# Moving the sample group's index work between the dense blocks, its pick into the attention, and rebuilding how the attention negates and spreads its maxima

## The chip, the cores and the metric

The kernel runs on one core of one Trainium2 chip. The metric is the device time of one launch in microseconds; shorter is better. The core has a matrix engine (TensorE, "PE" in the profile, with its weight loads listed apart as "PEld"), a vector engine (VectorE, DVE), an activation engine (ScalarE, ACT), a general engine (GpSimd, POOL), and an engine that here only issues transfers (SyncE, SP). Each engine runs its own instructions strictly in the order in which the program lists them; they meet only at semaphores.

## What is computed

The reference is one inference step of one decoder layer for two groups that share weights: a prompt of 1024 tokens, and a sample group of 8 sequences with one new token each and 1024 cached tokens in pages of 128. The branch that the change touches is the sparse attention: an indexer scores every earlier token, the 256 best are kept, and a softmax attention runs over those alone.

```python
def sparse_attend(q, iq, iw, k, v, ik, q_pos, k_pos, topk):
    isc = jax.nn.relu(jnp.einsum('bthd,bsd->bths', iq, ik).astype(jnp.float32) * IDX_DIM ** -0.5)
    isc = jnp.einsum('bths,bth->bts', isc, iw.astype(jnp.float32))
    isc = jnp.where(admissible[None], isc, -jnp.inf)
    top_val, top_idx = lax.top_k(isc, topk)
    ...
    s = jnp.einsum('bthgd,btjhd->bthgj', qg, kg).astype(jnp.float32) * HEAD_DIM ** -0.5
    p = jax.nn.softmax(jnp.where(valid[:, :, None, None, :], s, -jnp.inf), axis=-1)
    o = jnp.einsum('bthgj,btjhd->bthgd', p.astype(vg.dtype), vg)
```

There are 16 query heads of width 64 over 4 key heads, 8 index heads of width 64, and a second branch (a Mamba-2 state-space scan). Around the two stand a projection in, gates, a projection out and an MLP.

## The kernel before

**Order of the stages.** One program goes through: conditioning and the first norm; 58 dense blocks of the input projection (0 to 9, then a stage that transposes keys and computes the prompt's index scores, then 10 to 57); the state-space scan; the prompt's attention; the sample group's attention; the sample group's state step; the output projection and the MLP.

**Dense blocks.** `pe_blocks` is a hardware loop on PE over pairs of blocks; each block is 72 matmuls (`products`, line 231) on a pair of weight buffers that SP loads (`load_pair`) and POOL splits in a high and a low part (line 214). ACT takes each block's result out. In blocks 10 to 57 DVE first turns the queries (`rope`), then picks the top 256 of each row of the prompt's index scores: `pick` (line 831) runs 32 rounds, each a MAX8 (line 835, the eight largest of a row) and a MATCH_REPLACE8 (line 836, mark them). The last 16 blocks feed a short convolution on DVE (lines 821 to 825) and ACT (lines 681 to 691); after them PE makes small transposes at line 566.

**The prompt's attention.** It has 32 steps i = (t, j, u): t = 0 to 7 is a tile of 128 queries, j and u choose four of its heads; a step goes over t + 1 chunks of 128 keys. For each head `a` of a step PE computes all the scores once (`head`, line 1259, into two PSUM buffers used in turn, so that it waits for the maximum two heads earlier), and DVE finds each query's maximum (`top`, line 1356). Then DVE negates the four maxima of the step (`tops`, line 1366), PE turns them with one matmul of 512 columns against four identities (`turn`, line 1265), and DVE multiplies by a mask `own4` so that each head's row stands in its own columns, and writes them as extra rows of the query operand (`rows_of_tops`, line 1373). With this the second computation of the scores (`score`, lines 1278 to 1282), chunk by chunk, comes out with the maximum already subtracted; ACT takes Exp (line 1332) and PE multiplies with the values (`values`, line 1292). `AHEAD = 2` says by how many steps heads, tops and turn run ahead of score and values: in chunk 0 and the next chunks of step i, PE's order holds the heads of step i + 2, and behind its last chunk the turn of step i + 2.

When a step's values are done ACT takes them out (`taken(i - 1)`, lines 1325 and 1326, behind the Exp of the second chunk of step i). After each second step DVE divides (`finish`, lines 1379 and 1380: a reciprocal and a product, behind the third head of a step), and POOL multiplies by the branch's gate and adds to the sum M (`gate`, lines 1229 and 1231). POOL's order of one t is: `queries(t + 1)` (lines 1206, 1213, 1216: copies and low parts of the next tile's queries), gate(2t), gate(2t + 1). So the queries of t + 1 stand behind gate(2t - 1), which needs finish(2t - 1), which DVE does in step 4t. The first head of a tile, head(4t + 4, 0), waits for those queries (semaphore AT["q"], line 1250).

**The sample stage** begins when the last gate of the attention is done (AT["mul"]). Before that, SP has loaded the 64 pages of cached index keys. PE transposes them page by page (line 1459), ACT copies (lines 1542, 1543), PE accumulates index scores (line 1518) and applies head weights (line 1468); ACT copies the 8 rows of 1025 scores to `sP` (line 1547); DVE picks 256 in 32 rounds (lines 835, 836) and makes the mask (line 839). Meanwhile the pages of keys go through the same engines: loads issued by SP and ACT (lines 1429, 1430), transposes (line 1479), copies (lines 1551 to 1554), scores (line 1527). Then the mask joins the scores (line 1486), and softmax and values follow.

Of the kernel before, what the change touches and what calls it, by code (L numbers as in the profile page):

```python
# [17 lines left out]
F32 = mybir.dt.float32  # L18
# [30 lines left out]
K_ALL = K_END + 4 * P  # L49
# [27 lines left out]
def program(nc, x_prompt, x_sample, cache_k, cache_v, cache_idx_k, state_conv, state_ssm, page_table,  # L77
# [5 lines left out]
    with ExitStack() as ctx:  # L83
# [39 lines left out]
        iqs = sb("iqs", [64, 8, NB])  # L123
# [152 lines left out]
        with ExitStack() as A:  # L276
# [6 lines left out]
            m8 = sb("m8", [P, 8], F32, A)  # L283
            rows, rowb = iqT[0:96, 0, 0:P], iqT[0:64, 0, P:2 * P]
# [8 lines left out]
        with ExitStack() as Bs:  # L293
            gates = sb("gates", [P, 2, KT, NB], F32, Bs)
# [22 lines left out]
            with ExitStack() as B2:  # L317
# [3 lines left out]
                topc = sb("topc", [P, 2, P], F32R, B2)  # L321
                id4b = sb("id4b", [P, 4 * P], BF16, B2)
                id4r = sb("id4r", [P, 4 * P], F32R, B2)
                qt1 = sb("qt1", [P, 2, KT, P], F32, B2)
                k_lo = [k_lo0, sb("k_lo1", [P, 2, T], F32R, B2)]
# [4 lines left out]
                rs = [region[:, 2 * KT * P + 12 * P:2 * KT * P + 16 * P], cst[:, K_SIN:K_SIN + 4 * P]]  # L330
                own4 = region[:, 2 * KT * P + 16 * P:2 * KT * P + 20 * P]
                on = cst[:, K_COS:K_COS + 8 * P].rearrange("p (s c) -> p s c", s=2)
                mx = scT[:, 0:6].rearrange("p m c -> p (m c)")[:, 0:P]
            with ExitStack() as B3:
# [5 lines left out]
                iqz = sb("iqz", [64, NB * 64 + 72], F32, B3)  # L340
                bwt = sb("bwt", [8, 64], F32, B3)[:]
                m8b = sb("m8b", [P, 8], F32, B3)
                bwz = sb("bwz", [64, 8], F32, B3)
                sS, sP = sb("sS", [P, L], F32, B3)[:], sb("sP", [P, L], F32, B3)[:]
# [12 lines left out]
        with ExitStack() as C:  # L357
# [3 lines left out]
            zero = sb("zero", [P, P], F32, C)[:]  # L361
# [4 lines left out]
            sb("room", [P, REGION + TT + off(NT) // 2 + 2 * KT * NB - (KT * TT + TT + 2 * KT * NB + P + 4 * P + 3 * 16 + 2 * TT + D)], F32, C)  # L366
# [4 lines left out]
            d_lo = sb("d_lo", [P, 2, 2, P], F32R, C)  # L371
        x2T = M
# [50 lines left out]
        def sp_phase_a(sp):  # L423
# [46 lines left out]
            for n in range(len(PAIRS)):  # L470
                if n < 2:
                    sp.wait_ge(s_ada, N_ADA - 1 + n)
                else:
                    sp.wait_ge(s_split, 2 * n - 2)
                load_pair(sp, n)

# [17 lines left out]
        def pe_phase_a(pe):  # L494
# [64 lines left out]
            pe_blocks(pe, 10, B_OUT - 10)  # L559
# [13 lines left out]
        def act_phase_a(act, link):  # L573
# [89 lines left out]

            for b in range(18, 42):
# [7 lines left out]
                prev = ((d_z[b - 18] if b < 26 else d_g[b - 26]), O[:, s, 3:3 + TT])  # L672
            act.wait_ge(s_ev, 42)
# [10 lines left out]
            for m in range(16):  # L684
# [8 lines left out]
                if m:  # L693
                    conv_out(m - 1)
            conv_out(15)
# [15 lines left out]
        def dve_phase_a(dve, link):  # L711
# [33 lines left out]
            for h in range(8):  # L745
                link(dve.tensor_copy(iqs[:, h], iqT[64 * (h % 2):64 * (h % 2) + 64, h // 2, T:TT]))
# [57 lines left out]
            for b in range(10, 18):  # L804
# [6 lines left out]
                dve.tensor_copy(qs[:, b - 10], O[:, b % 2, 3 + T:3 + TT]).then_inc(s_qs, 1)  # L811
            for t in range(2, NT - 1):
                pick(dve, link, isc[:, off(t):off(t + 1)], m8[:], 0, ROUNDS, mb[:, off(t):off(t + 1)])
# [17 lines left out]
        def pick(dve, link, row, m8, r0, r1, out):  # L831


            for _ in range(r0, r1):
# [300 lines left out]
        AHEAD = 2  # L1135
        s_q = [sem("s_q0"), sem("s_q1")]
        s_ga, s_own = s_natd, sem("s_own")
        AT = {n: sem("att_" + n) for n in ("kh", "kl", "q", "q0", "s", "m", "top", "turn", "hm", "st", "e", "o", "r", "f", "g", "mul")}
# [9 lines left out]
        def sp_att(sp):  # L1148
            q3, g3 = d_q.rearrange("m p t -> p m t"), d_g.rearrange("m p t -> p m t")
            for t in range(NT):  # L1150
                if t == 0:
                    sp.wait_ge(s_sel, 1)
                elif t == 1:
                    sp.wait_ge(SD["done"], NT)
                    sp.wait_ge(s_out, 64)
                    sp.dma_start(own4, consts[:, K_END:K_ALL]).then_inc(s_own, 16)
# [7 lines left out]
                if t >= 2:  # L1164
                    sp.wait_ge(AT["mul"], 2 * (t - 1))
                if t:
# [76 lines left out]
        def pe_att(pe):  # L1243
# [3 lines left out]
            def head(i, a):  # L1247
# [7 lines left out]
                if a == 1 and i:  # L1255
# [6 lines left out]
            def turn(i):  # L1262

                pe.wait_ge(AT["top"], i + 1)
                pe.matmul(pj[:, 1, 0], topc[:, i % 2], id4r[:], start=True, stop=True).then_inc(AT["turn"], 1)

            def score(c):
# [13 lines left out]
                if barred:  # L1281
                    ins = pe.matmul(o, mb[:, off(t) + x * P:off(t) + x * P + P], id4b[:], start=False, stop=True)  # L1282
# [11 lines left out]
            for i in range(AHEAD):  # L1294
                for a in range(4):
                    head(i, a)
                turn(i)
            score(0)
            for c, (i, x) in enumerate(CHUNKS):
                n = STEPS[i][0] + 1  # L1300
                if c + 1 < len(CHUNKS):
                    score(c + 1)
                if i + AHEAD < N_STEPS:
# [4 lines left out]
                if i + AHEAD < N_STEPS and x == n - 1:  # L1308
                    turn(i + AHEAD)

        def act_att(act, link):
# [15 lines left out]

            for c, (i, x) in enumerate(CHUNKS):
# [8 lines left out]
        def dve_att(dve, link):  # L1337
# [3 lines left out]
            link(dve.tensor_copy(id4r[:].rearrange("p (a q) -> p a q", a=4), ident.unsqueeze(1).broadcast_to([P, 4, P])))  # L1341
            link(dve.tensor_copy(id4b[:].rearrange("p (a q) -> p a q", a=4), ident.unsqueeze(1).broadcast_to([P, 4, P])))
# [6 lines left out]
            def top(i, a):  # L1349

                t, j, u = STEPS[i]
                n, w = 4 * i + a, P * (t + 1)
                dve.wait_ge(AT["s"], n + 1)
                if n:
                    dve.wait_ge(AT["m"], n)
                dve.tensor_tensor_reduce(out=pjf[n % 2][:, 0:w], in0=pjf[n % 2][:, 0:w], in1=mb[:, off(t):off(t + 1)], scale=1.0,
# [731 lines left out]
```

## Time and profile before

| what | us |
|---|---|
| median of three timed runs | 2792.66 (2787.22 to 2798.78) |
| the profiled execution | 2795.84 |
| its span | 2794.0 |

The profile's page gives PE busy 2383.9 us (85% of the span), DVE 1557.5 (56%), POOL 903.7 (32%), ACT 516.3 (18%); the granted clock has a mean of 0.91. The times of the stages, read off the timeline, are:

| stage | from | to |
|---|---|---|
| dense blocks 10 to 57 | 421 | 967 |
| last convolutions and the scan | 967 | 1227 |
| prompt's attention | 1227 | 1589 |
| sample stage: index part | 1589 | 1647 |
| sample stage: pick, softmax, values | 1648 | 1780 |
| sample's state step | 1780 | 1853 |
| projection out, MLP | 1853 | 2794 |

To read the rows below: a time is in microseconds from the start of the span. An engine's timeline gives the start and length of an instruction (or of several alike, "x8"), and in square brackets how long the engine was idle before it and on whose signal it went on. PEclk is the granted TensorE clock as a share of its full 2.4 GHz. The chain of waits follows the work that ended last back from the end of the program.

### The profile page before, as it was taken

The page shows a single profiled execution, that of the slowest core. Times are in us where ns is not written, and L with a number is a line of the kernel's source. Part 1 is how long each engine was busy: PE and PEld are TensorE (multiplying, and loading weights), DVE is VectorE, ACT ScalarE, POOL GpSimd, SP SyncE. Part 2 cuts the span into 40 slices and gives each one's busy share as a digit, 9 for nine tenths or more (in the row PEclk, how much of TensorE's full clock was granted, in tenths as well). Part 3 has the DMA queues.
Part 4 walks back from the last instruction along what each step waited for, and adds up shares of the span by engine and source line. Part 5 has one row for each costly group of instructions (what it writes and reads, how often), then busy time and mean ns, then how long its engine had stood idle before and what let it go on. Part 6 is the DMA issues. An engine that isn't in the chain of part 4 may idle for free.

```text
span 2794.0 us, 33986 instructions
## 1 busy us (share of the span) xinstructions
PE 2383.9 (85%) x12940; PEld 2026.3 (73%) x12940; DVE 1557.5 (56%) x2183; ACT 516.3 (18%) x702; POOL 903.7 (32%) x713
## 2 busy tenths in 40 slices
PE   6979799999999857756799786659699999999997
PEld 4449649999999856643455443359599999999997
DVE  1055354799999957776666337441734343434435
ACT  3011141110023332222334311100210010101011
POOL 0033103333333143443231100343435454454542
PEclk8999769999999979878999867769899999999998
DMA  6641201222222132332121122451011101010101
GB/s 212 206 142 36 64 0 61 91 95 94 91 91 97 53 102 61 91 70 45 23 46 25 46 76 76 139 161 51 5 46 45 45 30 60 30 60 30 51 24 76
DMA packets 226715, 198.87 MB, mean 71 GB/s; under 512 B 24331, under 2 KB 211851, under 8 KB 226492
## 3 DMA queue, kind: packets, MB, share of 16 engines
q1 hardware_dynamic: 196186, 152.65, 19.4%
q10 hardware_dynamic: 30454, 45.31, 4.5%
q8 instruction: 36, 0.59, 0.1%
q14 instruction: 39, 0.32, 0.0%
HBM read 156.92 MB, written 41.13 MB: 71 GB/s over the span
## 4 chain that ended last, share of the span: by engine, by line
PE 18%; issue 16%; POOL 9%; DVE 8%; ACT 1%; ACTq 1%; POOLq 0%; DMA 0%; DVEq 0%
PE pj L231 7%; POOL d_hi L1827 3%; PE px L1292 3%; POOL d_lo L1828 3%; POOL whi L1827 2%; DVE sP L836 1%; DVE m8b L835 1%; PE pj L1499 1%; PE pj L1259 1%; PE pj L1279 1%; PE pj L1282 1%; PE pj L1278 1%; PE pj L1518 1%; DVE OC L403 1%; PE pj L386 1%
## 5 line engine op out<-in xcount | busy, mean ns | idle before, releaser
L231 PE MATMUL pj<-act_hi,whi 128*128 128x344 f32 x1344 | 431.4, 321 | 3.7 <-POOL wlo L214 2.4
L231 PE MATMUL pj<-act_hi,wlo 128*128 128x344 f32 x1344 | 430.5, 320 | 0.0
L231 PE MATMUL pj<-act_lo,whi 128*128 128x344 f32 x1344 | 430.2, 320 | 0.0
L206 POOL CAST whi<-raw 128x512 fp32r<-128x512 f32 (+2 forms) x108 | 75.8, 726 | 747.9 <-PE pj L231 572.9
L231 PE MATMUL pj<-ahi,whi 128*128 128x344 f32 x912 | 295.3, 324 | 20.0 <-POOL wlo L1828 17.4
L231 PE MATMUL pj<-ahi,wlo 128*128 128x344 f32 x912 | 293.0, 321 | 0.0
L231 PE MATMUL pj<-alo,whi 128*128 128x344 f32 x912 | 292.5, 321 | 0.0
L231 PE MATMUL pj<-u_hi,d_hi 128*128 128x344 f32 x768 | 247.0, 322 | 22.5 <-DVE tmp L1926 20.0
L231 PEld LDWEIGHTS pj<-act_hi,whi 128*128 128x128 f32 x1344 | 253.8, 189 | 4.8 <-issue 4.8
L231 PEld LDWEIGHTS pj<-act_hi,wlo 128*128 128x128 f32 x1344 | 253.7, 189 | 0.0
L231 PEld LDWEIGHTS pj<-act_lo,whi 128*128 128x128 f32 x1344 | 253.4, 189 | 0.0
L1924 DVE SCALAR_TENSOR_TENSOR M<-pj,modT,M 128x688 f32<-128x688 f32 x136 | 126.6, 931 | 225.1 <-PE pj L231 225.1
L231 PE MATMUL pj<-u_lo,d_hi 128*128 128x344 f32 x768 | 245.9, 320 | 0.0
L231 PE MATMUL pj<-u_hi,d_lo 128*128 128x344 f32 x768 | 245.4, 319 | 0.0
L1827 POOL TENSOR_TENSOR d_hi<-raw,zero 128x256 fp32r<-128x256 f32 x128 | 106.0, 828 | 379.7 <-PE pj L231 374.7
L1952 DVE TENSOR_TENSOR OC<-OC 128x1032 f32<-128x1032 f32 x32 | 53.3, 1667 | 305.3 <-ACT OC L1904 305.3
L231 PEld LDWEIGHTS pj<-ahi,whi 128*128 128x128 f32 x912 | 172.9, 190 | 24.3 <-issue 20.4
L214 POOL TENSOR_TENSOR wlo<-raw,whi 128x512 fp32r<-128x512 f32 (+2 forms) x108 | 173.8, 1625 | 5.3
L835 DVE MAX8 m<-region 128x8 f32<-128x384 f32 (+5 forms) x192 | 171.7, 894 | 6.0
L231 PEld LDWEIGHTS pj<-alo,whi 128*128 128x128 f32 x912 | 173.1, 190 | 0.0
L231 PEld LDWEIGHTS pj<-ahi,wlo 128*128 128x128 f32 x912 | 172.6, 189 | 0.0
L836 DVE MATCH_REPLACE8 region<-m,region 128x384 f32<-128x384 f32 (+5 forms) x192 | 168.2, 876 | 0.0
(357 smaller groups left out, 4421.7 us busy)
## 6 DMA issues: line engine op xcount, KB each, us to landing
raw<-in_w_ada SPq DMA_DIRECT2D x24, 1024.0 KB, 5.3
raw<-in_w_in SPq DMA_DIRECT2D x40, 512.0 KB, 5.1
raw<-in_w_up SPq DMA_DIRECT2D x16, 1024.0 KB, 5.4
raw<-in_w_down SPq DMA_DIRECT2D x16, 1024.0 KB, 4.9
scr_g<-O ACTq DMA_DIRECT2D x16, 516.0 KB, 2.6
scr_c<-E ACTq DMA_DIRECT2D x16, 516.0 KB, 2.6
raw<-in_w_in SPq DMA_DIRECT2D x8, 1024.0 KB, 5.3
xb<-scr_c SPq DMA_DIRECT2D x8, 1024.0 KB, 6.3
```

What stands on the lines that cost most here:

```text
L206: ins = pool.tensor_copy(whi[:, hs, 0:kt, c0:c1], a)
L214: ins = pool.tensor_tensor(wlo[:, hs, 0:kt, c0:c1], a, whi[:, hs, 0:kt, c0:c1].bitcast(F32), ALU.subtract)
L231: ins = pe.matmul(pj[:, hs, n, 0:W3], w[:, hs, k], a[:, k, c], start=(k == 0 and m == 0), stop=(k == kt - 1 and m == 2))
L386: ins = pe.matmul(pj[:, 1, c, 0:W3], ones, sq[:, k % 2, c * W3:(c + 1) * W3], start=(k == 0), stop=(k == KT - 1))
L403: dve.tensor_scalar(d[:, 0:T], d[:, 0:T], aff[:, k, 8:9], modT[:, sh * 8 + k, 8:9], ALU.mult, ALU.add).then_inc(s_h, 1)
L835: link(dve.max(m8, row))
L836: link(dve.match_replace(row, m8, row, PICKED))
L1292: pe.matmul(px[:, i % 2], vn[:, x, at:at + P], PT[:, c % 3], start=(x == 0), stop=(x == t)).then_inc(AT["o"], 1)
L1827: link(pool.tensor_tensor(hi, src, zero.unsqueeze(1).broadcast_to([P, src.shape[1], P]), ALU.add))
L1828: pool.tensor_tensor(lo, src, hi.bitcast(F32), ALU.subtract).then_inc(s_split, 1)
L1924: dve.scalar_tensor_tensor(a, prod[m % 2][:, 0:2], g, a, ALU.mult, ALU.add)
L1952: dve.tensor_tensor(OC[:, b], OC[:, b], OC[:, b], ALU.mult).then_inc(s_sq2, 1)
```

## The change

1. **Sample index part.** The page loads, transposes, copies and matmuls of the sample group's index scores leave the sample stage. SP issues the loads of one sequence's eight pages behind each weight pair 12 to 19; PE's loop over blocks 10 to 57 is cut into nine loops (18, 4, 4, 4, 2, 2, 2, 2 and 10 blocks), with the transposes (two sequences at a time, four groups of eight) and matmuls between them; ACT's copies stand between its evacuations; DVE builds the operands `iqz` and `bwt` ahead of its picks.
2. **Sample pick.** The 32 rounds on `sP` leave the sample stage and stand at the end of DVE's attention steps: one round in each of steps 12 to 19, two in each of steps 20 to 31.
3. **Negated maxima.** `top` computes -(score + mask) with a minimum, and writes it straight into `topc`, in a layout with one 128-column tile for each head. Line 1366's operation and semaphore go. `turn` is four matmuls of 128 columns, one for each head, that need no mask behind them; `own4` and its load go.
4. **Rows copied by ACT.** `rows_of_tops` is an ACT copy behind the Exp of a step's second chunk (for the step two ahead), no longer DVE's product.
5. **AHEAD = 3.** Heads and tops run three steps ahead; `turn(i + 2)` now stands in chunk 0 of step i, ahead of the heads of step i + 3.
6. **Key pages of sequences 0 and 1** are loaded during the attention: four each by SP at t = 4 and 5, and four each by ACT at steps 16 and 20. The others keep their order, with the slots renumbered. A few small buffers change places.

```diff
+                if 12 <= n < 12 + NB:
+                    if n == 12:
+                        sp.wait_ge(s_pt, 16)
+                        sp.wait_ge(SA["iqz"], 1)
+                    index_pages(sp, n - 12)
...
-            pe_blocks(pe, 10, B_OUT - 10)
+            pe_blocks(pe, 10, 18)
+            for q in range(4):
+                pe.wait_ge(s_pg[q % 2], 256 * (q // 2 + 1))
+                if q:
+                    pe.wait_ge(SA["ik"], 3 * q)
+                for k in range(8):
+                    ins = pe.transpose(pxf[:, k * P:k * P + P], iqT[:, q, k * P:k * P + P], ident)
+                ins.then_inc(SA["it"], 1)
+                pe_blocks(pe, 28 + 4 * q, 4 if q < 3 else 2)
...
+                for q in range(4):
+                    ins = pe.matmul(px[0:64, c], iqz[:, q], iqT[:, q, c * 512:c * 512 + 512], start=(q == 0), stop=(q == 3))
...
-            for h in range(8):
-                link(dve.tensor_copy(iqs[:, h], iqT[64 * (h % 2):64 * (h % 2) + 64, h // 2, T:TT]))
...
+            link(dve.memset(ROT[:, 0:4 * 64], 0.0))
+            for h in range(8):
+                for u in range(2):
+                    at = 8 * u + h
+                    link(dve.tensor_copy(ROT[half(u), at:at + 241:80], iqT[half(h % 2), h // 2, T + u:TT:2]))
...
-        AHEAD = 2
+        AHEAD = 3
...
+        def turned_at(i):
+            return 1 if STEPS[min(i + 1, N_STEPS - 1)][0] <= 3 else 0
+        def rounds_before(i):
+            return min(ROUNDS, max(0, i - 12) + max(0, i - 20))
...
             def turn(i):
-                pe.wait_ge(AT["top"], i + 1)
-                pe.matmul(pj[:, 1, 0], topc[:, i % 2], id4r[:], start=True, stop=True).then_inc(AT["turn"], 1)
+                pe.wait_ge(AT["m"], 4 * i + 4)
+                if i:
+                    pe.wait_ge(AT["hm"], i)
+                for a in range(4):
+                    ins = pe.matmul(pj[:, 1, turned_at(i), a * P:a * P + P], topc[:, i % 2, a], idr[:], start=True, stop=True)
+                ins.then_inc(AT["turn"], 1)
...
                 if c + 1 < len(CHUNKS):
                     score(c + 1)
+                if x == 0 and i + 2 < N_STEPS:
+                    turn(i + 2)
                 if i + AHEAD < N_STEPS:
                     for a in range(4):
                         if a * min(n, 4) // 4 == x:
                             head(i + AHEAD, a)
                 values(c)
-                if i + AHEAD < N_STEPS and x == n - 1:
-                    turn(i + AHEAD)
...
+            def rows_of_tops(i):
+                t, j, u = STEPS[i]
+                p = half(1 - u)
+                act.wait_ge(AT["turn"], i + 1)
+                act.activation(q_hm[p, t % 2, u, 4 * j:4 * j + 4].rearrange("p m t -> p (m t)"), pj[p, 1, turned_at(i)], ACT.Copy
+                               ).then_inc(AT["hm"], 1)
...
+                if i in (16, 20) and x == 0:
+                    page_loads(act, range(4, 8), (i // 4 - 4,))
                 act.wait_ge(AT["st"], c + 1)
...
+                if c and CHUNKS[c - 1][1] == 0 and CHUNKS[c - 1][0] + 2 < N_STEPS:
+                    rows_of_tops(CHUNKS[c - 1][0] + 2)
...
+                dve.tensor_tensor_reduce(out=pjf[n % 2][:, 0:w], in0=pjf[n % 2][:, 0:w], in1=mb[:, off(t):off(t + 1)], scale=-1.0,
+                                         scalar=3.0e38, op0=ALU.add, op1=ALU.min, accum_out=topc[:, i % 2, a, at:at + 1]).then_inc(AT["m"], 1)
...
-                if i + AHEAD < N_STEPS:
-                    tops(i + AHEAD)
-                    rows_of_tops(i + AHEAD)
+                r = rounds_before(i)
+                pick(dve, link, sP, m8b, r, rounds_before(i + 1), sP)
...
-            dve.wait_ge(SA["scc"], 1)
-            pick(dve, link, sP[0:8], m8b[0:8], 0, ROUNDS, sP[0:8])
-            dve.sem_inc(SA["pick"], 1)
```

## Rows read from the trace of the kernel before

**Rows 1.** Chain of waits around the sample stage (start us, us, what).

```profile
1587.87 1.27 POOL M L1231
...
1648.17 1.23 DVE m8b L835
...
1730.19 0.69 DVE sP L839
...
1730.98 4.01 PE pj L1486 x6
```

**Rows 2.** Timeline of ACT and PE, sample keys (start, length, operation, [idle before]).

```profile
1590.16 7.78 ACTq L1430 DMA_DIRECT2D pg<-in_cache_k  x8
...
1657.07 1.94 PE L1479 MATMUL px<-cst,pg 128*128 128x128 f32 x8 [5.59 <-ACT kTb L1552]
...
1675.72 3.94 PE L1527 MATMUL pj<-kTb,qz 128*128 128x512 f32 x12
...
1699.14 1.07 PE L1479 MATMUL px<-cst,raw 128*128 128x128 f32 x8 [0.87 <-ACT kTb L1552]
...
1715.42 5.70 PE L1527 MATMUL pj<-kTb,qz 128*128 128x512 f32 x12 [2.83 <-ACT kTb L1554]
```

**Rows 3.** Windows per t: length, busy PE PEld DVE ACT POOL, PEclk, DMA.

```profile
1246.22:1303.57 57.35, 35.62 (x93) 18.82 (x93) 35.52 (x80) 15.44 (x26) 18.81 (x13) 0.77 0.14 28
1303.57:1340.41 36.84, 27.73 (x82) 14.30 (x81) 24.02 (x46) 11.89 (x20) 13.75 (x9) 0.91 0.22 43
1340.41:1383.21 42.80, 34.43 (x108) 18.23 (x107) 26.02 (x44) 14.28 (x24) 13.76 (x9) 0.92 0.18 38
1383.21:1429.03 45.82, 40.69 (x139) 21.99 (x138) 30.20 (x47) 16.68 (x29) 13.76 (x9) 0.96 0.18 35
1429.03:1475.17 46.14, 44.85 (x157) 24.59 (x156) 30.80 (x44) 19.06 (x33) 13.80 (x9) 1.00 0.16 35
1475.17:1526.63 51.46, 51.46 (x177) 28.41 (x176) 31.77 (x44) 21.44 (x36) 13.80 (x9) 1.00 0.12 28
1526.63:1581.00 54.37, 54.37 (x178) 27.95 (x176) 20.64 (x25) 23.72 (x40) 5.12 (x4) 1.00 0.10 23
```

**Rows 4.** Timeline of POOL in the attention: the low parts of the queries.

```profile
1285.31 4.77 POOL L1216 TENSOR_TENSOR q_hl<-region,q_hl 64x1024 fp32r<-64x1024 f32 x2
...
1320.49 4.79 POOL L1216 TENSOR_TENSOR q_hl<-qt,q_hl 64x1024 fp32r<-64x1024 f32 x2
...
1446.93 4.81 POOL L1216 TENSOR_TENSOR q_hl<-region,q_hl 64x1024 fp32r<-64x1024 f32 x2
...
1493.38 4.79 POOL L1216 TENSOR_TENSOR q_hl<-qt,q_hl 64x1024 fp32r<-64x1024 f32 x2
```

**Rows 5.** Waits in the attention (us, times, longest), and PE's timeline.

```profile
PE pj L1265 <- DVE topc L1366: 40.6, 20, 5.0
...
1290.13 0.62 PE L1259 MATMUL pj<-whi,q_hl 128*128 128x384 f32 x2 [1.20 <-POOL q_hl L1216]
```

**Rows 6.** Timeline of DVE and POOL at the start of t=5.

```profile
1435.85 3.35 DVE L1379 RECIPROCAL cst<-cst 128x512 f32<-128x512 f32 x1
...
1440.06 1.27 POOL L1229 TENSOR_TENSOR cst<-cst,ga 128x512 f32<-128x512 f32 x1 [20.26 <-issue]
```

**Rows 7.** Timeline of DVE and ACT, and PE's waits, in the dense blocks.

```profile
309.20 1.56 DVE L746 COPY iqs<-iqT 64x8 f32<-64x8 f32 x8
...
967.99 1.21 ACT L691 ACTIVATE E<-pj,par,taps 128x1032 f32<-128x1032 f32 x1
...
976.48 0.23 DVE L821 SCALAR_TENSOR_TENSOR E<-scT,taps,E 128x8 f32<-128x8 f32 x1
...
PE pj L566 <- DVE scT L825: 14.3, 1, 14.3
```

**Rows 8.** Busy windows in the attention's first steps (columns as in 3).

```profile
1258.90:1264.00 5.10, 0.36 (x2) 0.11 (x1) 4.87 (x5) 1.18 (x2) 1.38 (x2) 0.79 0.00 0
1264.00:1271.00 7.00, 5.70 (x11) 3.26 (x12) 2.91 (x11) 0.60 (x1) 1.15 (x1) 0.50 0.00 0
```

More of the change, by code:

```diff
@@ L558, in pe_phase_a @@
             pe.wait_ge(s_ir, len(IDX))
-            pe_blocks(pe, 10, B_OUT - 10)
+            pe_blocks(pe, 10, 18)
[3 more added lines that the diff above has]
+                    pe.wait_ge(SA["ik"], 3 * q)
+                for k in range(8):
+                    ins = pe.transpose(pxf[:, k * P:k * P + P], iqT[:, q, k * P:k * P + P], ident)
+                ins.then_inc(SA["it"], 1)
+                pe_blocks(pe, 28 + 4 * q, 4 if q < 3 else 2)
+            pe.wait_ge(SA["ik"], 12)
+            pe.transpose(px[0:64, 1, 0:8], bwt, ident[0:8, 0:8])
+            for q in range(4):
+                ins = pe.matmul(px[0:64, 0, 0:1], iqz[:, q], iqT[:, q, T:L], start=(q == 0), stop=(q == 3))
+            ins.then_inc(SA["it"], 1)
+            pe_blocks(pe, 42, 2)
+            pe.wait_ge(SA["ik"], 14)
+            pe.matmul(px[0:8, 0, 0:1], bwz, iqT[0:64, 0, T:L], start=True, stop=True).then_inc(SA["it"], 1)
+            pe_blocks(pe, 44, 2)
+            pe.wait_ge(SA["ik"], 15)
+            for c in range(2):
+                for q in range(4):
+                    ins = pe.matmul(px[0:64, c], iqz[:, q], iqT[:, q, c * 512:c * 512 + 512], start=(q == 0), stop=(q == 3))
+            ins.then_inc(SA["it"], 1)
+            pe_blocks(pe, 46, 2)
+            pe.wait_ge(SA["ik"], 16)
+            for c in range(2):
+                ins = pe.matmul(px[0:8, c], bwz, iqT[0:64, 0, c * 512:c * 512 + 512], start=True, stop=True)
+            ins.then_inc(SA["it"], 1)
+            pe_blocks(pe, 48, B_OUT - 48)
             pe.wait_ge(s_ev, B_OUT)
@@ L662, in act_phase_a, with sample_keys @@
             act.wait_ge(s_qs, 8)
+            def sample_keys(q):
+                act.wait_ge(SA["it"], q + 1)
+                act.activation(iqT[:, q, 0:T], pxf, ACT.Copy).then_inc(SA["ik"], 1)
+                for u in range(2):
+                    at = T + 2 * q + u
+                    act.activation(iqT[half(u), q, T:L], ikT[half(u), at:at + 1], ACT.Copy).then_inc(SA["ik"], 1)
             for b in range(18, 42):
@@ L1165, in sp_att @@
                     sp.wait_ge(AT["mul"], 2 * (t - 1))
+                if t in (4, 5):
+                    if t == 4:
+                        sp.wait_ge(s_pt, 16)
+                    page_loads(sp, range(0, 4), (t - 4,))
                 if t:
@@ L1254, in head @@
                     pe.wait_ge(AT["m"], n - 1)
-                if a == 1 and i:
+                if a == 1 and t > 3:
                     pe.wait_ge(AT["hm"], i)
@@ L1281, in score @@
                 if barred:
-                    ins = pe.matmul(o, mb[:, off(t) + x * P:off(t) + x * P + P], id4b[:], start=False, stop=True)
+                    ins = pe.matmul(o, mb[:, off(t) + x * P:off(t) + x * P + P], id4b, start=False, stop=True)
                 ins.then_inc(AT["st"], 1)
@@ L1296, in pe_att @@
                     head(i, a)
-                turn(i)
+                if i < 2:
+                    turn(i)
             score(0)
@@ L1433, in sp_smp @@
         def sp_smp(sp):
-            sp.wait_ge(s_pt, 16)
-            for half in range(2):
-                with sp.Fori(0, NB // 2) as i:
-                    for k in range(8):
-                        v = sp.value_load(pgt[0:1, bass.ds(i * 8 + (half * 32 + k), 1)], min_val=0, max_val=n_phys - 1)
-                        sp.dma_start(idx_pages[:, bass.ds(i * 8 + (half * 32 + k), 1)],
-                                     cache_idx_k[0, bass.ds(v, 1)].rearrange("a s d -> s a d")).then_inc(s_pg[half], 16)
             sp.wait_ge(AT["mul"], 2 * NT)
@@ L1569, in dve_smp @@
             link(dve.memset(qzf, 0.0))
-            link(dve.memset(iqzf, 0.0))
             for j in range(2):
```

160 lines of the change are left out of this document (60 added, 100 removed).

## The prediction, made before the changed kernel was run

> **What bounds the kernel now.** I read the list of busy times first, then the chain of waits, then windows by stage, because each part of the change touches another stage. The list (in the table above) has PE busy for 85% of the span, so an edit pays only where PE is idle. The chain shows one such place at once: from the last gate of the attention (POOL, ended 1589.14) it goes through ACT's loads, PE's small index matmuls and then only DVE's rounds until the mask meets the scores on PE at 1730.98 [rows 1]. In those 141.8 us PE waits for an index part of 59 us and for 32 rounds of (1730.19 - 1648.17)/32 = 2.56 us each.
>
> The windows by t show the attention, cut at the first Exp of each t [rows 3]. In t = 2 to 5 PE works 27.7 of 36.8, 34.4 of 42.8, 40.7 of 45.8 and 44.9 of 46.1 us; in t = 6 and 7 it is never idle. The list of waits says where the idle time is: 20 waits, 40.6 us in all, of the turn for DVE's negated maxima, and only small ones for POOL's queries, as the 1.20 us before a head at 1290.13 [rows 5]. The reader should see from that last row that the queries now arrive almost exactly when they are first asked for: at no profit, and with nothing to spare.
>
> **Sample stage: -64 us.** The change takes away the index part and puts the rounds into the attention. What is then late next is the key part, which now runs beside the rounds. It starts when PE transposes the first key pages. The first two sequences' pages are there already; ACT issues eight loads for the next two, 7.78 us [rows 2], then four more (half of that, 3.9), before its first copy; this begins about 0.5 + 0.5 + 7.8 + 3.9 = 12.7 us after the last gate, and I allow 13.6 until the second sequence's transposes. Now those stand at 1657.07, and the last of the eight sequences' scores ends at 1715.42 + 5.70 = 1721.12 [rows 2]: 64.0 us, a pace set by ACT's issues and copies that the change doesn't touch. So the mask meets the scores after 77.6 us in place of 141.8: a gain of 64 (60 to 68). The rounds cost nothing here if they are through by then. They are: the last two stand in step 31, whose tops are none.
>
> **Dense blocks: +6.5 us.** PE gets four groups of eight transposes, 1.07 to 1.94 us a group [rows 2], taken at 1.0 = 4.0 because the clock is up there; eight matmuls of 512 columns and fp32 (12 of which four are narrow take 3.94 [rows 2], so 0.86 each) = 6.9, two more = 1.7, and about 0.9 for the narrow ones: 13.5 us. They lie on PE's path, which is full in those blocks, but PE is not what ends the stage: ACT is through with the last block at 969.20 and DVE takes it up at 976.48, 7.3 us later, and PE then waits 14.3 us for DVE at line 566 [rows 7]. So of the 13.5 the first 7.3 are covered by DVE's lateness: +6.2. DVE itself gets 16 copies, a memset and a product, and loses eight copies of 1.56/8 = 0.2 us [rows 7]: about +2 net for the copies and 0.6 for the others, at most 3.8 if all lies in its way. The larger counts; I take +6.5. For the eight more loop entries and the waits before the inserted pieces the trace has no row; ACT's copies are behind two blocks of PE work and so covered, an entry is bounded by nothing and by the 0.2 us of one instruction; the range is 4 to 10. SP's 64 small loads stand ahead of weight pairs 13 to 20; each pair has two blocks (22 us) of time, and 64 issues at the 0.97 of one of ACT's [rows 2] are 7.8 a pair: hidden, but up to 8 if one pair is late.
>
> **Attention: +62 us.** Three edits give something back. Line 1366 and its semaphore (the 40.6 us of waits) and line 1373 leave DVE; ACT's copy of 64 rows is no longer and stands in an engine with room (19 of 46 us in t = 5 [rows 3]). The turn is four matmuls instead of one with the same number of columns and three more weight loads: eight pairs of load and small matmul take 1.07 to 1.94 [rows 2], so four take 0.54 to 0.97, against one matmul now: -0.2 to +0.6 a step, and I take +0.6 as it is no longer ready early.
>
> The step that decides is AHEAD = 3. The first head of tile t + 1 needs POOL's queries(t + 1). These stand behind gate(2t - 1) on POOL, that behind finish(2t - 1) on DVE, and this behind the values of the last step of t - 1, which are taken in step 4t. Nothing of that chain is changed. In t = 5 it reads: first Exp 1429.03 [rows 3], reciprocal 1435.85 to 1439.20, gate from 1440.06 [rows 6], low parts of the queries done at 1446.93 + 4.81 = 1451.74 [rows 4]: 22.7 us after the tile began. In the six tiles the queries come 23.2 (first, reckoned in its own tile), 21.7, 22.8, 23.4, 22.7 and 23.0 us after its start (four of the six ends stand in [rows 4]). With two steps of lookahead the head is asked for in step 4t + 2, after two steps of 9 to 13 us: just in time. With three it is asked for in step 4t + 1, chunk 0, one step earlier. PE takes its instructions in order: behind the waiting head stand the values and scores of step 4t + 1, hence ACT's Exps and the rest of the tile.
>
> So each tile becomes its wait D until the queries, unchanged, plus three whole steps, where now two follow. Up to now the part behind D is 13.5, 15.1, 20.0, 22.4, 23.4 and 28.5 us for t = 1 to 6 (window minus D; t = 0 and 1 as one window, D = 43.9). A step without waits is a quarter of PE's busy time of the tile plus 0.6 for the turn [rows 3]: 5.1 (an eighth of the first window), 7.5, 9.2, 10.8, 11.8, 13.5. Three of them are 15.2, 22.6, 27.6, 32.3, 35.4, 40.4. What PE did of step 4t + 1 before it stopped (one score, one turn, about 2 us) is offset by the heads behind the wait, which alternate with DVE's maxima. The differences are 1.7, 7.5, 7.6, 9.9, 12.0 and 11.9: +50.6. The saving of the removed waits is in this already, since steps are counted at PE's busy time. ACT's eight loads at steps 16 and 20 are 3.9 us each ahead of the first Exp, at the head of the chain to the queries: 0 to 7.8, I take 3.9. In t = 7 PE is full: 0. DVE's rounds fall in its idle time: in t = 5 it works 30.8/4 = 7.7 us a step, less 1.3, plus two rounds 5.1 = 11.5 beside PE's 11.8; 0 to 8 in all if one stands ahead of each reciprocal, I take 0.
>
> The clock adds to this. After a stretch of 5.1 us in which PE did 0.36, the next 7 us were granted 0.50, the lower of its two levels (1.2 and 2.4 GHz) [rows 8]; in t = 5 and 6 the clock is 1.00. Six new waits of some 10 us will each be followed by such a stretch. A stretch of 7 us at half costs up to 3.5 if all of it is matmul; part of it lies beside DVE's alternation; I take 1.3 each, 8 in all, with 0 to 30 as bounds. Attention: 50.6 + 3.9 + 8 = +62.5 (45 to 85).
>
> The Trainium skill (TensorE: Matmul & The Clock Gate, Part 1, "What's actually happening") says that the default state is throttled and activity releases the throttle. The rows above agree for the stretch after the idle one. By that rule, at each of the six waits the clock would go down, which is the dearer rival below rather than my 8.
>
> **Sum.** -64 + 6.5 + 62.5 = +5. The profiled execution, 2795.84 with 2794.0 of span, lies 3.2 above the median of the three runs; the sum on the median is 2792.66 + 5 = 2797.7, 2798 rounded (2801 for an execution like the profiled one).
>
> **The rivals.** *The wait for the queries is hidden* (faster). If D shrinks, the loss does. The chain from the tile's start has 6.8 us until the reciprocal, of which two Exps and two copies on ACT need some 3.3 (19.06/33 = 0.58 each [rows 3], and PE's pace between them); DVE, free of lines 1366 and 1373, could start 3.5 earlier. Six tiles: -21, giving 2777. If the wait didn't bind at all, the tiles would be PE's busy time plus 2.4: 30.1, 36.8, 43.1, 47.2, 53.9, 54.4 with the first 57.4 as now, 323 in place of 335: -12, and 2792.66 - 64 + 6.5 - 12 = 2723. For it speaks only that PE's bound is near in t = 6; against it D, which is twice a step.
>
> *PE stays at the lower clock after each wait* (slower). Place: the first 10 us behind each of the six waits. Price: 5 us each, 30 rather than 8: 2820. It decides for slower from 2.8 us a wait (17 in all), where the sum passes 2806.6. For it: the 0.50 of [rows 8]; against it: the heads and scores behind the wait come densely in t = 4 to 6.
>
> *The rounds are not hidden* (the change doesn't do what it says). DVE at 11.5 of 11.8 us a step in t = 5 has nothing to spare; a round that is left over or stands in the way costs 2.56. Four of them: 2808.
>
> **How the numbers follow.** Forecast, 0.42 (2782 to 2812 by the bounds of its terms); wait partly hidden, 0.18 (2777); fully, 0.10 (2723); lower clock, 0.22 (2820); rounds in the way, 0.08 (2808). I give 2798. The range 2752 to 2828 leaves out the fully hidden wait and a tenth of the rest. A difference of 0.5% (14 us: below 2778.7 or above 2806.6) is about what a measurement of this kernel can tell from none. Faster: 0.10, two thirds of 0.18, and 0.06 of the forecast's edge = 0.28. Slower: 0.22, half of 0.08, 0.03 of the edge = 0.29. Within: 0.43.
>
> **What would show it.** Right: PE waits of 6 to 12 us for POOL's q_hl before a head in each of t = 1 to 6, no wait for topc; the tiles t = 2 to 6 at 44, 50, 56, 58, 63 us; from the last gate to the mask's matmul 78 us, with no MAX8 behind the gate; DVE's line 825 and PE's 566 six us later. Wrong: q_hl done within 15 us of a tile's start, or tiles at PE's busy time; a clock of 0.50 long behind each wait; MAX8 behind the last gate.

## The result and the profile after

The changed kernel takes 2775.82 us (median of 5 runs, 2768.45 to 2777.88) against 2792.66 before: a ratio of 0.9927, 95% interval 0.9910 to 0.9943. It is faster by 0.7%, where I had forecast 2798 and called "within 0.5%" the likeliest. The time lies inside the range (2752 to 2828), close to the rival "wait partly hidden" (2777).

Cut into stages by the timelines, the two profiled executions (span 2794.0 and 2774.0) and a second one of each kernel (spans 2785.8 and 2773.3) give, in microseconds:

| stage | before | again | after | again | forecast | measured |
|---|---|---|---|---|---|---|
| start to the end of the prompt's index scores | 420.0 | 413.0 | 412.6 | 412.1 | 0 | varies |
| to the small transposes behind the dense blocks | 561.1 | 559.6 | 567.8 | 567.8 | +6.5 | +6.6 |
| to the attention's first Exp | 265.1 | 264.3 | 265.8 | 265.8 | 0 | +0.7 |
| attention, first Exp to last gate | 342.9 | 342.9 | 389.0 | 389.0 | +62.5 | +46.1 |
| last gate to the softmax's maximum | 145.9 | 145.9 | 80.1 | 80.3 | -64 | -65.8 |
| the rest | 1059.0 | 1060.2 | 1058.8 | 1058.4 | 0 | -0.1 |

The changes of the last column are those of the first pair and sum to -12.5. In the second pair the dense blocks' row is +8.2 and the next one +1.5; these two rows move by 1.5 and 0.8 us between the two executions of the kernel before. The first row moves by 7 us between them, and the change takes only eight copies of 0.2 us on DVE (line 746) out of that stage, so it is left out of the account.

The sample stage, from the chain of waits of the changed kernel (start us, us, what), beside [rows 1]:

```profile
1633.82 1.27 POOL M L1309
...
1648.32 1.03 ACT kTb L1582
...
1707.41 5.70 PE pj L1570 x12
1713.11 2.04 PE pj L1536 x6
1715.17 1.24 DVE scol L1608
```

There is no DVE round behind the last gate any more: from 1635.09 to the mask's matmul at 1713.11 are 78.0 us, forecast 77.6. That matmul itself takes 2.04 in place of the 4.01 of [rows 1].

The attention, from the list of PE's waits of the changed kernel (us in total, times, longest), beside [rows 5]:

```profile
PE pj L1337 <- POOL q_hl L1294: 59.6, 6, 10.6
...
PE pj L1346 <- DVE topc L1455: 20.3, 10, 3.4
```

The six waits of a head (line 1337) for the next tile's queries are there, 8.4 to 10.6 us each, and the turn's waits (line 1346) are halved, not gone. The busy windows by t, columns as in [rows 3]:

```profile
1246.09:1302.84 56.75, 34.12 (x118) 21.10 (x118) 25.66 (x66) 19.86 (x35) 17.68 (x12) 0.77 0.13 28
1302.84:1345.07 42.23, 27.98 (x94) 15.91 (x93) 19.16 (x38) 14.28 (x25) 13.70 (x9) 0.80 0.19 38
1345.07:1397.93 52.86, 38.14 (x136) 21.59 (x134) 30.62 (x50) 16.66 (x28) 13.69 (x9) 0.84 0.21 47
1397.93:1452.94 55.01, 42.44 (x148) 23.74 (x148) 33.64 (x49) 18.95 (x32) 13.71 (x9) 0.88 0.21 48
1452.94:1511.20 58.26, 46.41 (x158) 26.24 (x159) 41.84 (x57) 21.10 (x37) 13.74 (x9) 0.91 0.14 30
1511.20:1574.27 63.07, 54.65 (x189) 30.35 (x188) 48.28 (x62) 23.62 (x40) 13.75 (x9) 0.95 0.03 9
1574.27:1635.08 60.81, 52.72 (x175) 26.76 (x173) 39.02 (x42) 25.89 (x44) 7.65 (x6) 0.96 0.00 0
```

In t = 5 PE now works 46.4 of 58.3 us, where it worked 44.9 of 46.1: the tile is longer by almost exactly PE's idle time. The wait in t = 5, from the timelines of POOL and PE:

```profile
1469.67 4.75 POOL L1294 TENSOR_TENSOR q_hl<-region,q_hl 64x1024 fp32r<-64x1024 f32 x2
...
1474.47 1.11 PE L1337 MATMUL pj<-whi,q_hl 128*128 128x512 f32 x2 [9.82 <-POOL q_hl L1294]
```

The queries are done at 1474.42, 21.5 us after the tile began, and PE goes on 0.05 later, after 9.82 us.

The end of the dense blocks, from the timelines of ACT, DVE and PE, beside [rows 7]:

```profile
974.30 1.21 ACT L741 ACTIVATE E<-pj,par,taps 128x1032 f32<-128x1032 f32 x1
...
975.62 0.23 DVE L886 SCALAR_TENSOR_TENSOR E<-scT,taps,E 128x8 f32<-128x8 f32 x1 [1.73 <-ACT E L741]
...
980.31 3.57 PE L603 MATMUL pj<-cst,scT 128*11 128x128 f32 x16 [7.11 <-DVE scT L890]
```

DVE now waits for ACT (1.73 us) where it was 7.3 us behind, and PE's wait for DVE fell from 14.3 to 7.1.

### The profile page after: what moved, and what is told of

It is laid out like the page before. It is cut to its first block and busy times, and to the rows that moved or that the text cites. A ratio compares the mean times of both kernels' runs of the same rounds, so it can differ in the third digit from the quotient of the medians.

```text
span 2774.0 us, 33835 instructions
## 1 busy us (share of the span) xinstructions
PE 2350.9 (85%) x12980; PEld 2023.4 (73%) x12980; DVE 1506.2 (54%) x2125; ACT 529.8 (19%) x733; POOL 901.4 (32%) x713
## 5 line engine op out<-in xcount | busy, mean ns | idle before, releaser
L230 PE MATMUL pj<-u_hi,d_hi 128*128 128x344 f32 x768 | 247.0, 322 | 22.6 <-DVE tmp L1946 20.1
L1972 DVE TENSOR_TENSOR OC<-OC 128x1032 f32<-128x1032 f32 x32 | 53.6, 1676 | 305.0 <-ACT OC L1924 305.0
L230 PEld LDWEIGHTS pj<-ahi,whi 128*128 128x128 f32 x912 | 172.6, 189 | 24.3 <-issue 20.4
L1455 DVE CUSTOM_DVE_ANT_0 pj<-pj,mb 128x128 f32<-128x128 f32 (+7 forms) x128 | 96.6, 771 | 135.4 <-PE pj L1337 134.9
```

The costliest lines, as they stand in the source:

```text
L230: ins = pe.matmul(pj[:, hs, n, 0:W3], w[:, hs, k], a[:, k, c], start=(k == 0 and m == 0), stop=(k == kt - 1 and m == 2))
L1972: dve.tensor_tensor(OC[:, b], OC[:, b], OC[:, b], ALU.mult).then_inc(s_sq2, 1)
```

## The experiments

Theory W: the loss in the attention is the wait for the queries. AHEAD = 3 asks for them one step earlier, while the chain that makes them (values taken, reciprocal, gate, then POOL's copies) ends where it did. The rivals: the loss lies in the lookahead or the new turn itself, or in the rounds and page loads put into the attention. "The attention" is the stretch from its first Exp to the last gate. All ratios are to the kernel before on the same chip.

**Queries ahead of the gate (e1).**

```diff
-            for t in range(NT):
-                if t + 1 < NT:
-                    queries(t + 1)
-                gate(2 * t)
-                gate(2 * t + 1)
+            queries(1)
+            for t in range(NT):
+                gate(2 * t)
+                if t + 2 < NT:
+                    queries(t + 2)
+                gate(2 * t + 1)
```

> The changed kernel with one thing reordered: POOL makes the queries of t + 1 ahead of gate(2t - 1) instead of behind it. Theory W (the 59.6 us of waits of the heads for the queries are what AHEAD = 3 costs, and the chain over finish and gate sets them): the queries come some 11 us after a tile's start instead of 21 to 25, the six waits fall from 59.6 us to under 15, the attention (first Exp to last gate) from 389 to 330 to 345, the run to 2718 to 2735. Rival L (the loss lies in the lookahead itself: heads, turns and rounds crowd PE and DVE, and another wait takes the place): the attention stays above 370, the run above 2755.

Measured: 2713.32 us, ratio 0.9717 (0.9690 to 0.9743). The attention takes 324.0 us. The list of PE's waits has no wait for q_hl left; the largest in the attention is

```profile
PE pj L1347 <- DVE topc L1456: 23.6, 11, 4.3
```

and POOL's timeline around the start of t = 5 (1412.80) shows queries, then gate:

```profile
1411.41 2.13 POOL L1284 CAST q_hm<-region 64x1024 fp32r<-64x1024 f32 x2 [7.62 <-PE px L1375]
1413.60 1.89 POOL L1291 CAST q_hl<-region 128x2048 fp32r<-128x2048 f32 x1
1415.58 4.81 POOL L1294 TENSOR_TENSOR q_hl<-region,q_hl 64x1024 fp32r<-64x1024 f32 x2
1422.67 1.28 POOL L1307 TENSOR_TENSOR cst<-cst,ga 128x512 f32<-128x512 f32 x1 [2.28 <-issue]
```

The queries start when the last values of the old tile are through and end 7.6 us after the new one began; the old tile's gate stands behind them, and nobody on PE waits for it. Theory W holds. Its ranges were too careful: 324.0 lies below the 330 to 345 expected, 2713 below 2718 to 2735, and the attention is 18.9 us shorter than before the change. This version is 62 us faster than the changed kernel and 81 us faster than the one before. Two windows over the whole attention (the changed kernel, then this one) part the 65.0 us between them:

```profile
1246.09:1635.08 388.99, 296.46 (x1013) 165.70 (x1012) 238.20 (x361) 140.37 (x238) 93.92 (x63) 0.88 0.13 27
```

```profile
1249.69:1573.68 323.99, 287.05 (x1013) 161.50 (x1012) 240.52 (x361) 140.19 (x238) 94.23 (x63) 0.95 0.15 33
```

The same matmuls (1013 records in each) keep PE busy 9.4 us longer with the waits than without (296.46 against 287.05; granted clock 0.88 against 0.95); the other 55.6 are idle time.

**AHEAD = 2 (e2).**

```diff
-        AHEAD = 3
+        AHEAD = 2
...
-                if x == 0 and i + 2 < N_STEPS:
-                    turn(i + 2)
...
                 values(c)
+                if i + 2 < N_STEPS and x == n - 1:
+                    turn(i + 2)
...
-                if c and CHUNKS[c - 1][1] == 0 and CHUNKS[c - 1][0] + 2 < N_STEPS:
-                    rows_of_tops(CHUNKS[c - 1][0] + 2)
+                if x == 0 and i and i + 1 < N_STEPS:
+                    rows_of_tops(i + 1)
```

> The changed kernel with AHEAD = 2 and the turn behind a step's last chunk, as before; negation by the maximum itself, ACT's copies, the rounds in the attention and the moved index part stay. Theory W: the waits for the queries go to about 3 us as in the kernel before; the attention is at 335 to 348 (342.9 before the change, less up to 7 for what left DVE, plus up to 5 for rounds and page loads), the run at 2722 to 2737. Rival L': the rounds and loads in the attention cost by themselves; the attention stays at 360 or more, the run at 2747 or more.

Measured: 2735.08 us, ratio 0.9799 (0.9769 to 0.9828); attention 343.9 us, within 1 of the kernel before. The waits:

```profile
PE pj L1346 <- DVE topc L1455: 27.3, 13, 4.2
...
PE pj L1337 <- POOL q_hl L1294: 5.0, 2, 4.2
```

So rounds, page loads, ACT's copies, the new negation and the new turn together cost the attention 1 us net here: the turn's waits fall by 13.3 (40.6 to 27.3), while PE's busy time in the attention rises by 8.2 (289.2 to 297.4) and the waits for the queries by 2.6. The loss comes with the third step; this run also puts the turn and ACT's copy of the rows back behind a step's end, and the next run changes the lookahead alone.

**The kernel before with AHEAD = 3 (e3).**

```diff
-        AHEAD = 2
+        AHEAD = 3
```

> The kernel before with AHEAD = 3 and nothing else. Theory W: it loses what the changed kernel's attention lost, 40 to 52 us, six waits of 8 to 11 us for the queries: 2833 to 2845. Rival (the loss needs the rounds, the page loads or the new turn): under 2805.

Measured: 2851.23 us, ratio 1.0211 (1.0188 to 1.0234); attention 396.5 us, +53.6.

```profile
PE pj L1259 <- POOL q_hl L1216: 52.3, 6, 9.1
PE pj L1265 <- DVE topc L1366: 39.0, 19, 5.0
```

The one number does it alone, with six waits of 8.2 to 9.1 us; the queries come 23.1, 21.7, 22.7, 23.3, 22.6 and 23.0 us after the tiles' starts, as before the change. The loss is a little above the 40 to 52 expected, and the run above its 2833 to 2845: the turn's waits stay at 39.0 beside the new ones, and PE's busy time is 9.1 us longer (298.3 against 289.2, granted clock 0.86 against 0.93).

**The kernel before with queries first (e4).** The edit is that of e1.

> The kernel before with the queries of t + 1 ahead of gate(2t - 1) and nothing else. Theory W: with two steps of lookahead the queries are just in time, so their being earlier gives only the two waits of 1.2 us: 2787 to 2793. Rival (queries are late for more than their two waits show): 2780 or less. It also shows what the stages ahead of the attention do without any change there: the conditioning stage took 7.5 us less in the changed kernel's profile than in that of before, though no line of it is changed; if that is chance of a run, it varies here too.

Measured: 2790.34 us, ratio 0.9979 (0.9963 to 0.9996), attention 339.7 us (-3.2). With two steps the queries had been just in time; earliness buys about what the two waits (2.4 us) showed.

**Page loads by SP (e5).**

```diff
-                    page_loads(sp, range(0, 4), (t - 4,))
+                    page_loads(sp, range(0, 8), (t - 4,))
...
-                if i in (16, 20) and x == 0:
-                    page_loads(act, range(4, 8), (i // 4 - 4,))
```

> The changed kernel with ACT's eight key page loads at steps 16 and 20 given to SP, at t = 4 and 5. The prediction charged them 3.9 us. Theory P (they stand ahead of the first Exp of tiles 4 and 5 and so delay the chain to the queries): the attention falls from 389.0 by 3 to 8 us. Rival (PE stands still in those tiles for 10 us anyway and the loads hide in it): the attention stays within 1.5 us of 389.0, the run within 6 of 2776.

Measured: 2777.01 us, ratio 0.9925 (0.9895 to 0.9955); attention 390.9 us. It rose by 1.9, so neither expectation on it was met (a fall of 3 to 8, or a change within 1.5); the run lies within 6 of 2776, as the rival said. The rise is in the first window, ahead of any load, which takes 61.0 us against 56.8 in the changed kernel:

```profile
1250.53:1311.54 61.01, 38.43 (x115) 24.05 (x117) 25.66 (x66) 20.05 (x35) 17.66 (x12) 0.70 0.13 26
```

Its 4.3 us are PE's busy time (38.43 against 34.12) at a lower granted clock (0.70 against 0.77). The tiles 3 to 5, around the loads, take 50.4 + 53.2 + 59.6 = 163.2 against 166.1. By this reading the loads cost about 2.9, near the 3.9 that I had charged; the run as a whole doesn't show it.

**Rounds left in the sample stage (e6).**

```diff
-                r = rounds_before(i)
-                pick(dve, link, sP, m8b, r, rounds_before(i + 1), sP)
-                if r < ROUNDS == rounds_before(i + 1):
-                    dve.sem_inc(SA["pick"], 1)
...
             dve.sem_inc(SA["qz"], 1)
+            pick(dve, link, sP, m8b, 0, ROUNDS, sP)
+            dve.sem_inc(SA["pick"], 1)
             dve.wait_ge(SA["s"], 1)
```

> The changed kernel with the 32 rounds left in the sample stage, beside the key part; the index part stays in the dense blocks. Theory S (the key part of 78 us would hide nearly all of the 82 us of rounds, and the rounds in the attention fall into DVE's idle time): from the last gate to the softmax's maximum 86 to 92 us in place of 80.1, the attention 386 to 390, the run 2780 to 2787. Rival (the rounds delay reciprocals and maxima in the attention): the attention falls to 380 or less, the run to 2775 or less.

Measured: 2792.14 us, ratio 0.9989 (0.9970 to 1.0008). From the last gate to the softmax's maximum 90.4 us, within the 86 to 92 expected. Two timelines, PE's last scores and mask, and the mask that DVE makes behind its last round:

```profile
1708.83 5.71 PE L1566 MATMUL pj<-kTb,qz 128*128 128x512 f32 x12 [3.05 <-ACT kTb L1580]
...
1723.86 0.69 DVE L906 TENSOR_SCALAR cst<-cst 8x1025 f32<-8x1025 f32 x1
...
1724.65 3.99 PE L1532 MATMUL pj<-cst 8*128 8x512 f32 x6 [10.12 <-DVEq L1604]
```

The key part is through at 1714.54 and PE waits 10.12 us for the rounds. The attention is 393.1, of which 332.1 behind its first window, against 332.2 with the rounds in it: rounds cost the attention nothing. The expectations of 386 to 390 for it and of 2780 to 2787 for the run were missed; the first window is 61.0 here too, as in e5. By the 90.4, of the 65.8 us of the sample stage the index part's move gives 55.5, and the pick's move 10.3. The run is up by 16, more than those 10; the first window accounts for 4 of the rest.

**Queries first and AHEAD = 2 (e7)**: the edits of e1 and e2 together.

> The changed kernel with both POOL's queries ahead of gate(2t - 1) and AHEAD = 2. With queries early, what is a third step of lookahead worth? Theory T (it takes the turn a step away from its own maxima and so saves part of PE's waits for them): the attention 336 to 342 us against 324.0 with three steps, the run 2726 to 2732. Rival (all the gain is the queries'; the third step is worth nothing): 322 to 328, the run 2711 to 2717.

Measured: 2737.13 us, ratio 0.9776 (0.9739 to 0.9813), attention 344.4 us, turn's waits 28.3. With early queries the third step, with the place of the turn that goes with it, is worth 20.4 us (344.4 to 324.0), 2 to 8 more than the theory had. Most of it isn't what the theory names: the turn's waits fall by 4.7 (28.3 to 23.6) and PE's idle time by 5.9; the other 14.5 are PE's busy time (301.6 against 287.1; granted clock 0.91 against 0.95). Ten of the 20.4 us lie in the first window (t = 0 and 1). The windows of t = 0, this run and then e1:

```profile
1256.11:1279.02 22.91, 16.73 (x42) 10.23 (x41) 8.10 (x26) 7.71 (x14) 4.89 (x4) 0.50 0.00 0
```

```profile
1249.69:1262.08 12.39, 10.10 (x41) 6.02 (x40) 6.19 (x23) 7.40 (x14) 1.44 (x1) 0.93 0.00 0
```

The whole tile was at 0.50 here. In e2, with the same lookahead, t = 0 took 18.3 us at 0.87, so the lookahead alone doesn't set that clock. In t = 2 to 6 the gain is 8.1 us, in t = 7 2.3.

**The kernel before, queries first and AHEAD = 3 (e9)**: the edits of e3 and e4 together.

> The kernel before with queries ahead of gate(2t - 1) and AHEAD = 3; negation, mask product and turn as before (the turn stands right behind its own four heads). Theory T: the 38 us of PE's waits for the negated maxima stay, as in the kernel before with AHEAD = 3, so the third step gives nothing: attention 335 to 343 us, run 2785 to 2793. Rival (the third step alone gives the gain, wherever the turn stands): attention 324 to 330, run 2774 to 2780.

Measured: 2792.51 us, ratio 0.9990 (0.9974 to 1.0007), attention 336.7 us.

```profile
PE pj L1266 <- DVE topc L1367: 41.5, 19, 7.0
```

Here the third step gives 3.0 (339.7 to 336.7): 1.1 in t = 0 and 1 and 2.1 in t = 7, while t = 2 to 6 take 220.7 against 220.4. So inside the tiles it gives nothing, as Theory T said. That it pays where the turn is taken away from its heads (e1 against e7) fits this. But this kernel also lacks ACT's copies and the new negation, and no run has three steps in the changed kernel with the turn right behind its heads, so that the turn's place is the cause is not shown.

**Both kernels once more (e10, e11)**, unedited.

> The kernel before, once more, for its profile. The conditioning stage took 113.7 us in the profile of before and 106.0 in that of after, on unchanged lines. If that is chance of an execution: 106 to 112 here, and the other stages as before within 1 us (index scores to the small transposes 561.1, attention 342.9, last gate to softmax 145.9). If it belongs to the program of before: 113 or more.

> The changed kernel, once more, for its profile. Its first window of the attention (t = 0 and 1) was 56.8 us in the profile of after, but 61.0 in two variants that don't differ there. If that is chance: 56 to 62 here, with the other tiles within 1 us of after's (332.2 in all), the attention 389 to 394.

Measured: spans 2785.8 and 2773.3; their stages are in the table above. The conditioning stage of the kernel before took 113.4 us again, so this execution doesn't show it as chance. But it doesn't go with the kernel either: it took 115.5 in e7 and 111.8 in e6, both programs of the changed kind, and 106.9 and 108.7 in e3 and e4, both of the old. And from its end to the end of the index scores the kernel before took 247.6 and then 240.4. The first window of the changed kernel was 56.8 again, so that the 61.0 of e5 and e6 belongs to those two runs; it is PE's busy time at a lower clock, as shown in e5, and why the clock was lower there stays open.

## Why the prediction was wrong

**The sample stage** was right: -64 forecast, -65.8 measured, with the key part late next and the rounds through by then (the last MAX8 begins 1617.08, 18 us ahead of the last gate). The 2 us beyond are the mask's six matmuls, 2.04 in place of 4.01. That the rounds' move counts for 10.3 of it and the index part's for 55.5 is e6's result.

**The dense blocks** were right: PE's busy time between the index scores and the small transposes rose by 13.8 us (545.46 to 559.27; forecast 13.5), the wait for DVE took up 7.2 of it (forecast 7.3), and the stage is longer by 6.6 (forecast 6.5), or by 8.2 in the second pair. The nine loops show no price of their own: PE's idle time in the stage beside that one wait is 1.4 us both before and after. The Trainium skill (Runtime: NRT & Kernel Launch, "Instruction fetch mechanics") warns that a taken branch outside the prefetched pages stalls the fetch; no such stall shows in this idle time.

**The attention** was right in its mechanism and wrong in its size, and the size decided the sign. By tile:

| t | 0, 1 | 2 | 3 | 4 | 5 | 6 | 7 | sum |
|---|---|---|---|---|---|---|---|---|
| forecast, D and three steps | 59.1 | 44.3 | 50.4 | 55.7 | 58.1 | 63.4 | 62.5 | 393.5 |
| after | 56.8 | 42.2 | 52.9 | 55.0 | 58.3 | 63.1 | 60.8 | 389.0 |
| queries first | 46.9 | 32.0 | 42.5 | 41.7 | 47.1 | 53.0 | 60.8 | 324.0 |

To the first line I added 3.9 for the page loads and 8 for the clock: 405.4. Taken alone these two were about right: 2.9 by e5's tiles, 9.4 by e1. But the measured tiles hold both already, and the first line, which doesn't, is still 4.5 above their sum. The step that failed is **the price of the steps that follow the wait**, "a quarter of PE's busy time of the tile plus 0.6 for the turn". Without loads and clock the change costs the attention 46.1 - 2.9 - 9.4 = 33.8 us where "D and three steps" came to 50.6: 16.8 too much. This takes away what two other runs gave, so it is an estimate. Three parts of the 16.8 can be named.

*The turn at +0.6 a step*, the largest: 18 steps of it are 10.8 us. My rows don't give it. Four pairs take at most 0.97, and the one matmul of 512 columns that they replace took 0.79, which leaves +0.2; and the slow end, 1.94 us for eight, stood at a granted clock of 0.50, the 1.07 at 1.00. What the new turn costs shows in t = 6, where PE has next to no idle time, at a clock of 1.00, in the kernel before and in e1, e2 and e9. Three steps of lookahead with the old turn (e9) and with the new one (e1):

```profile
1470.75:1522.48 51.73, 51.73 (x174) 28.48 (x176) 31.43 (x44) 21.50 (x36) 13.82 (x9) 1.00 0.12 29
```

```profile
1459.92:1512.88 52.96, 52.91 (x189) 29.50 (x188) 48.05 (x62) 23.59 (x40) 13.80 (x9) 1.00 0.04 11
```

The four steps are 1.2 us longer, +0.3 a step; of PE's work only the turn and its place differ. With two steps of lookahead and the turn in its old place it is the same: 52.76 in e2 against 51.46 in [rows 3]. So of the 10.8 some 5.5 were too much. The groups by line of the same t = 6, new turn (e1) and old (the kernel before; count, busy, mean ns), don't show this price:

```profile
L1347 PE MATMUL pj<-idr,topc 128*128 128x128 f32 x16 | 3.0, 309 | 0.0
```

```profile
L1265 PE MATMUL pj<-id4r,topc 128*128 128x512 f32 x4 | 3.2, 792 | 0.0
```

By them sixteen matmuls of 128 columns are no dearer than four of 512. But the records of matmuls overlap (a turn of e1 begins at 1474.03 and lasts 0.74 us, the head behind it begins at 1474.62), and only the length of a stretch without idle time shows what PE pays.

*The last tile*, which I had at 0, is 1.7 shorter. With three steps of lookahead the heads of one step fewer stand in it; in e3 and e9, with the old turn, it takes 60.4 against 62.5.

*The clock in the base.* PE's busy times of t = 2 to 4 in [rows 3] were read at 0.91 to 0.96. In e4, with the matmuls of the kernel before, those of t = 4 take 38.8 at 1.00 in place of 40.7: three quarters of the difference, 1.4 us, were counted there and again in the 8.

That makes 8.6; for the other 8 no run names a cause. With the turn at +0.3 alone the attention would have come to +57 and the total to about -1: still "within". So it was not one term that hid the gain, but a base that was too dear with true surcharges on top. That the first line lies within 2.5 us of every tile is luck: what the steps had too much stood for the clock and the loads.

**"Nothing of that chain is changed"** held. D is 27.4, 20.7, 22.5, 21.2, 21.5 and 23.2. The first follows a tile 0 of only 12.4 us: 39.7 from the start of the first window, where I had 43.9. Of the others the two smaller values of t = 4 and 5 come from ACT's loads, which push the tile's first Exp back and not the queries (with SP's loads they are 23.0 and 22.9). So the rival that came out nearest in time, queries 3.5 us earlier in each tile, is not what happened.

**The waits for the maxima** I had counted as gone: 20.3 us of them stay in the changed kernel, against my sign "no wait for topc". Some lie ahead of a wait for the queries (in t = 1 some 6 us) and so cost nothing; what they cost behind it, the too dear steps made up for by chance.

**The rival "fully hidden"** (attention -12, run 2723) is not what the change did, but it describes e1 (-18.9, 2713): the wait costs 65.0 us between e1 and the changed kernel, 74.5 by my two sums (62.5 and -12).

**The lower clock** was a minor matter. Windows of the changed kernel just before and behind the wait in t = 5:

```profile
1462.00:1474.40 12.40, 2.66 (x13) 1.43 (x11) 6.45 (x9) 2.85 (x5) 11.16 (x7) 0.81 0.61 127
1474.40:1485.00 10.60, 10.53 (x29) 6.06 (x30) 4.85 (x9) 1.79 (x3) 0.02 (x1) 0.74 0.00 0
1485.00:1495.00 10.00, 10.00 (x39) 5.93 (x38) 8.88 (x13) 5.15 (x9) 0.00 (x0) 1.00 0.01 2
```

Behind the wait the granted clock is 0.74 on the mean of 10.6 us, and 1.00 in the next ten. The Trainium skill's rule that activity releases the throttle (TensorE: Matmul & The Clock Gate, Part 1) agrees; the price by e1's windows is 9.4 us for six waits, not the 30 of the rival.

**What stays open.** The stages sum to -12.5, the medians differ by 16.8 (the interval is 16 to 25). The first stage, which varies by 7 us between executions, can hold the difference, but no run assigns it. Open too are 8 us of the price of the steps, and why t = 0 and 1 ran at a lower clock in e5, e6 and e7.

## What to carry to other kernels

A deeper lookahead pays only if everything that the earlier instruction needs is also made earlier: find what each moved wait depends on, on every engine, and look at where the producer stands in its own queue. Here one reordering on POOL turned a loss of 46 us in the attention into a gain of 19, and the third step from -45 into +20 (of which 10 lie in a first window that ran at a lower clock without it). And where two large terms of opposite sign nearly cancel, each small term matters: take the middle of a bound and not its careful end, ask whether the base already holds what a surcharge adds, and read the price of an instruction from the length of a stretch in which its engine has no idle time.

## What the runs showed of the hardware

In the changed kernel PE's stretches behind an idle wait of 8 to 10 us were granted 0.71 to 0.86 on the mean of the next 10.6 us in the six tiles; its matmuls took 9.4 us more of PE's time than the same ones in e1. Splitting one matmul of 512 columns in four of 128, each with its own weight load, cost PE some 0.3 us a step in t = 6 at full clock (52.96 against 51.73 us for four steps, e1 and e9; 52.76 against 51.46, e2 and the kernel before), although the busy time of the matmuls' own records didn't rise (3.0 against 3.2 us for four steps).
